# SyncE begins the next first-matrix pieces without waiting for half of the current second matrix

### What does this kernel compute?

```python
u = xb @ w1[e] + b1[e]                 # xb: the tokens of expert e, D = 1024; w1[e] is 1024 x 2048 (8 MB)
y = clamped_swiglu(u) @ w2[e] + b2[e]  # w2[e] is 1024 x 1024 (4 MB)
return y.astype(jnp.float32) * wt[:, None]
```

### What does the change do?

SyncE no longer waits for the piece `W2[1]` of expert `e - 2` to have landed before it issues the loads of the first matrix of expert `e`. The register that counted those arrivals goes too. The wait for each piece's room remains.

```diff
--- before.py
+++ after.py
@@ -500,13 +500,10 @@
                 sp.wait_ge(u_ps[1], f + 1)
                 apart(sp)
 
-            second_in = sp.alloc_register("sp_second_in")
-            sp.reg_mov(second_in, 0)
             with sp.Fori(1, E // 2) as pair:
                 for slot in range(2):
                     e = 2 * pair + slot
                     add_steps(bass.ds(e - 2, 1))
-                    sp.reg_add(second_in, second_in, 16)
                     load = steps_of(e)
                     expert = expert_at(e)
                     with sp.If(load > 0):
@@ -514,10 +511,6 @@
                         f = sp.snap(full, min_val=0, max_val=STEPS_MAX)
                         value = sp.snap(landed[slot], min_val=16, max_val=16 * E)
                         sp.reg_add(landed[slot], landed[slot], 16)
-                        other = sp.snap(second_in, min_val=16, max_val=16 * E)
-                        sp.wait_ge(w2_in[1], other)
-                        apart(sp)
-
                         for k in range(KT):
                             sp.wait_ge(w1_in[slot][k], value)
                             apart(sp)
```

### Where does the old version spend its time?

One profiled execution on the slowest core, in us unless ns is written; L12 is line 12 of the kernel. 1 busy time (PEld: TensorE's weight loads), 2 busy tenths in 40 slices (PEclk: granted clock), 3 DMA queues, 4 the chain that ended last, 5 costly groups with the idle time before them and its releaser, 6 DMA issues.

```text
span 1357.1 us, 28664 instructions
## 1 busy us (share of the span) xinstructions
PE 1203.8 (89%) x8787; PEld 429.6 (32%) x8788; DVE 464.0 (34%) x936; ACT 204.3 (15%) x459; POOL 281.1 (21%) x414
## 2 busy tenths in 40 slices
PE   4989997477999989997989998989999989998883
PEld 1433546322333323322323332323323323332231
DVE  3399545512223323231223322222232223222217
ACT  3124333000111101010111111111101111111111
POOL 3036001111122211221212221211122212221211
PEclk9989997698999999997989999999999999998986
DMA  9775515699857999999997999999167999999966
GB/s 337 295 282 223 216 71 217 257 407 419 330 239 290 419 421 405 383 419 419 420 419 302 391 420 420 369 418 420 33 272 316 418 421 386 383 419 420 418 259 273
DMA packets 80156, 462.95 MB, mean 341 GB/s; under 512 B 11922, under 2 KB 12066, under 8 KB 31488
## 3 DMA queue, kind: packets, MB, share of 16 engines
q1 hardware_dynamic: 52080, 314.72, 57.2%
q10 hardware_dynamic: 17568, 126.14, 22.6%
q0 software_dynamic: 10480, 21.71, 4.5%
HBM read 453.07 MB, written 16.91 MB: 346 GB/s over the span
## 4 chain that ended last, share of the span: by engine, by line
PE 66%; DMA 20%; DVE 7%; issue 4%; ACT 1%; ACTq 0%; POOL 0%; SPq 0%; POOLq 0%; DVEq 0%
PE bank L1610 31%; PE bank L1638 21%; DMA W<-in_expert_w 14%; PE bank L1518 4%; DMA OV<-h_rows,src_cur 2%; PE bank L1619 2%; DVE W L1033 2%; DMA W<-in_w_ada 2%; PE bank L1598 2%; PE bank L1469 2%; PE bank L1439 1%; PE bank L1682 1%; DMA W<-y_rows 1%; PE bank L1585 1%; PE bank L1401 1%
## 5 line engine op out<-in xcount | busy, mean ns | idle before, releaser
L1610 PE MATMUL bank<-W,OV 128*32 128x512 f32 x5056 | 562.0, 598 | 16.7 <-issue 16.7
L1638 PE MATMUL bank<-W,OV 128*32 128x512 f32 x2528 | 319.4, 642 | 45.8 <-DMA W<-in_expert_w 33.7
L1610 PEld LDWEIGHTS bank<-W,OV 128*32 128x32 f32 x5056 | 171.7, 111 | 382.6 <-issue 379.1
L1276 DVE TENSOR_TENSOR OV<-bank,OV 128x512 f32<-128x512 f32 x79 | 54.6, 691 | 373.8 <-PE bank L1610 340.4
L1289 DVE COPY OV<-bank 64x512 f32<-64x512 f32 x79 | 54.7, 693 | 299.2 <-PE bank L1638 297.0
L1638 PEld LDWEIGHTS bank<-W,OV 128*32 128x32 f32 x2528 | 78.1, 115 | 225.5 <-issue 166.4
L637 POOL DMA_INDIRECT OV<-h_rows,src_cur x102 | 103.9, 1019 | 59.9 <-POOL src_cur L632 43.3
L632 POOL COPY src_cur<-OV 128x2 int32 (+1 forms) x51 | 10.9, 215 | 404.6 <-PE bank L1598 404.6
L857 ACT ACTIVATE OV<-OV 128x256 f32<-128x256 f32 x79 | 35.4, 448 | 375.9 <-DVE OV L1278 369.3
L862 ACT ACTIVATE OV<-bank 128x256 f32<-128x256 f32 x98 | 37.6, 384 | 217.4 <-PE bank L1619 175.5
L1619 PE MATMUL bank<-ident,store 128*128 128x128 f32 x196 | 46.6, 320 | 19.9 <-DVE store L1284 14.8
(11 more groups left out here) (278 smaller groups left out, 748.4 us busy)
## 6 DMA issues: line engine op xcount, KB each, us to landing
W<-in_expert_w SPq DMA_DIRECT2D x252, 1024.0 KB, 4.8
W<-in_expert_w ACTq DMA_DIRECT2D x120, 1024.0 KB, 9.3
W<-in_w_ada SPq DMA_DIRECT2D x24, 1024.0 KB, 9.5
W<-y_rows SPq DMA_DIRECT2D x8, 1024.0 KB, 11.9
W<-in_w_in SPq DMA_DIRECT2D x2, 2048.0 KB, 12.3
W<-in_w_out SPq DMA_DIRECT2D x2, 2048.0 KB, 8.8
store<-in_x SPq DMA_DIRECT2D x4, 512.0 KB, 5.4
W<-in_w_in SPq DMA_DIRECT2D x2, 1024.0 KB, 16.1
```

The source lines that it names most:

```text
L1276: TTo(u_sb[:, hf, :], bank[hf][:, :], b1_cur, ALU.add).then_inc(u_ok[hf], 1)
L1610: last = mm(bank[hf][H * j:H * j + H, :], xT[:, hf, k % QM, H * (k // QM):H * (k // QM) + H], W1[:, slot, k, UW * j:UW * j + UW], start=(k ...
L1638: last = mm(bank[4 + hf][H * j:H * j + H, :], gT[:, hf, r, H * c:H * c + H], W2[:, c, r, HW * piece:HW * piece + HW], start=(c == 0), stop ...
```

### How fast was the old version?

| | |
|---|---|
| median of 3 runs | 1353.32 us (1350.18 to 1357.76) |
| the profiled execution | 1358.97 us, span 1357.1 us |
| TensorE matmuls busy | 1203.8 us (89%), granted clock 0.938 |
| DMA queues q1, q10 | 57.2% and 22.6% of 16 engines' span |
| stage 430 to 650 us | 220.00 us, PE busy 201.70, DMA share 1.00, 412 GB/s |
| stage 650 to 860 us | 210.00 us, PE busy 198.89, DMA share 0.96, 394 GB/s |
| stage 940 to 1080 us | 140.00 us, PE busy 135.46, DMA share 0.66, 265 GB/s |
| stage 1080 to 1270 us | 190.00 us, PE busy 178.28, DMA share 0.99, 407 GB/s |

### What was expected?

The prediction took TensorE and the DMA engines as nearly balanced in the expert stage (430 to 650 us). It summed 1353.3 plus about 1.5 us, called no change, and predicted 1355 us, range 1347 to 1367.

### What happened to the run time?

Change in run time: +1.6%.

The changed kernel takes 1375.31 us (median of 4 runs, 1371.23 to 1380.12) against 1354.18 us before on the same chips; the ratio is 1.0162 (95% interval 1.0121 to 1.0203). The profiled execution's span is 1375.6 us, 18.5 us over the 1357.1 us of before. In the changed kernel the `up` matmuls are L1603 and the `down` matmuls L1631.

A forecast was written before the change was run, and what follows sets the result against it.

The forecast's parts named there:

- That no bandwidth is lost while the wait holds: Expert stage: during SyncE's wait, the second matrix's pieces can fill the engines alone, so removing it hardly saves bandwidth.
- That q1 is not dry while SyncE waits, so that earlier loads only stand behind its backlog: Around 661 us: q1 still holds 50.7%; loads 3 to 5 us earlier take nothing from the second matrix.
- The price where q1 does run dry: At a handful of experts: second matrix's rate halves briefly, landing perhaps 2 us later; 0 to 10 us in all.
- That part comes back because the first matrix lands sooner: Where q1 runs dry: the sooner first matrix leaves a smaller backlog, partly returning the 0 to 10 us; no separate size.
- The opposite case: Most dense stretches: q1 dry, 14 waits each grow about 1.5 us, as many new; about 1375 us; slower by over 0.5%: 0.28.

### Why was the prediction wrong?

**The main cause.** Without the wait, the first-matrix loads take half of the bandwidth from the second matrix at the moment when a one-half expert needs it. Behind a large expert (4 to 9 halves of 32 rows) the first-matrix queue q1, SyncE's, has run empty. With the wait, the four pieces (4 MB) of the next expert's second matrix, on ScalarE's queue q10, then had nearly all the bandwidth (at expert 8, counted from 0 in the list, 98.2% over eight microseconds), and TensorE waited for none of them. Without it, SyncE starts its 8 MB 6.4 us sooner, the shares become 62.7% and 37.8%, and later pieces land 5.06 us apart, 1 MB at about 207 GB/s, half of the 420 that the engines move together. A one-half expert has only 10.9 us from its first `up` to its first `down` matmul, so TensorE stands. The six such experts took 30.0 us more in all, 23.1 us of it idle time of TensorE and 6.9 us slower matmuls. With the wait kept only for one-half experts the kernel took 1353.58 us (ratio 1.0006), with the wait kept only for the others 1369.65 us (1.0122), against 1375.31 us (1.0162) with none.

**That no bandwidth is lost while the wait holds: right.** Both kernels moved 3.4 MB in the same eight microseconds of expert 8. There was no gain to be had from filling idle engines there.

**That q1 is not dry while SyncE waits, so that earlier loads only stand behind its backlog: the step that failed.** It was read from one place, around 672 us, where the first-matrix queue held 50.7%, and taken for the stage. That place is an expert (12) in the middle of a dense run, where the DMA engines are never idle, and it did behave as said: its time was 30.9 us before and 30.6 after. A one-half expert in the same situation, expert 10, took 24.6 and 25.0 us, and its queues stood at 51.0% and 46.8% before and 50.9% and 46.8% after. But six others follow an expert with 4 to 9 halves, during which both first-matrix slots fill and the queue drains. Reading the queue shares just behind one of those would have shown it (1.9% for q1 from 552 to 560 us).

**The price where q1 does run dry, 2 us at each of a handful of experts and 0 to 10 us in all, of which the sum took 1.5: mis-sized.** The handful was right (six), the price per expert was 5.0 us on average (2.0 to 6.9), 30.0 us in all. A stall of two pieces costs what 1 MB takes at half rate for each, less what the matmuls of the piece ahead cover: 3.25 and 3.12 us at expert 8. TensorE's clock adds to it: the granted clock over that expert was 0.89 before and 0.84 after. Just before the first stall sixteen `down` matmuls took 1.92 us at a granted clock of 1.00 (2.4 GHz); the eight behind it took 1.94 us at 0.50 (1.2 GHz), and those behind the second 1.93 us. From the next expert's first `up` to its first `down` matmul it took 24.6 instead of 23.7 us. Before the change too the clock was granted at 0.65 to 0.71 in that expert's `down` pass, so the stalls are not the only thing that lowers it.

**That part comes back because the first matrix lands sooner: at some places.** Behind expert 8 nothing came back. The windows below (us, busy times and counts by engine, granted clock, DMA share, GB/s) run over experts 10 and 13 of the list, before,

```profile
600.00:624.50 24.50, 15.84 (x108) 3.91 (x104) 3.77 (x8) 1.96 (x5) 3.99 (x6) 0.74 1.02 421
...
692.00:749.40 57.40, 57.40 (x514) 18.98 (x514) 17.41 (x36) 6.86 (x18) 12.93 (x21) 1.00 0.83 334
```

and after.

```profile
608.40:633.40 25.00, 16.04 (x112) 3.92 (x108) 3.77 (x8) 1.96 (x5) 3.99 (x6) 0.79 1.01 420
...
700.20:757.50 57.30, 57.30 (x510) 18.91 (x510) 17.45 (x36) 6.86 (x18) 13.07 (x21) 1.00 0.70 283
```

The stall of expert 8 let the engines get 6.8 us, some 2.8 MB, ahead. At expert 10 the two queues still shared evenly, so its second matrix came no sooner. At the five-half expert 13, which is bound by TensorE, the slots were full earlier and the engines moved 283 GB/s instead of 334 over 57.3 us: 16.2 MB against 19.2, and the lead was spent as idle DMA time.

Elsewhere the early loads did pay. Expert 19, right behind a stalled one, took 27.0 instead of 29.6 us: its wait of 2.63 us for the second matrix is gone. Experts 27 to 29 took 6.6 us less together; with the wait kept only for larger experts they took 5.7 us less, and with it kept only for one-half experts they took 0.3 us more, so this goes with the loads behind one-half experts. The first four experts took 5.2 us less: TensorE stood 5.17 us between expert 1's last `down` and expert 2's first `up` matmul, and after the change it did not stand there. The profile names no releaser for that idle time. Against it, experts 5, 6, 15 and 16 took 3.0 us more in all. Leaving the wait out for the first four experts alone was not tried.

**The opposite case was named, and its number came out by luck.** The prediction gave about 1375 us if q1 is empty behind the wait in most of the dense stretches, from each of 14 waits of TensorE growing by 1.5 us and as many new ones. The direction and the halved rate were right. But the condition held at six experts only; the waits at experts 6, 10, 12, 16 and 23 changed by 0.3 us at most, and the number of waits went from 14 to 21. The six experts got nine new waits of 0.8 to 3.4 us, 21.8 us in all; with the slower matmuls, and less what came back elsewhere, that happened to make up the same sum.

**What the shares rest on.** With work in both, the queues shared about evenly (51.0 and 46.8%, 50.7 and 51.6%), and q10 had 97 to 100% when q1 was empty. The Trainium skill, page "DMA: Bandwidth & Descriptors", section "Queues, rings and completion order", says that each engine takes turns between the queue rows that it has work for; the trace agrees. That the loss is of shared bandwidth and not of issuing was shown by a run in which four of the early loads were cut to an eighth of their bytes: with more packets in q1 than in the changed kernel, the six `down` times (first to last `down` matmul) came to 26.1 us, against 51.5 with full loads and 25.1 before.

What stays open is why the kernel with the wait only behind larger experts came out some microseconds under the one with no wait. Their intervals overlap, and its times go with the granted clock: 1373.89 and 1374.02 us at 0.931, 1365.42 and 1363.09 us at 0.938 and 0.942, where the kernel with no wait had 0.929 to 0.934.

### What carries over to other kernels?

A wait that keeps one DMA queue back while the other fills the engines acts as a priority, and here it left no bandwidth unused; before removing it, ask which of the two transfers is needed next, and how much work hides it in the smallest case. Read the queue shares at each kind of place, above all just behind the large work items, where prefetch has run full and its queue is empty. A prefetch that gets ahead is worth only what is used before the next stretch that is bound by compute, where the buffers fill anyway: the lead of expert 8 was lost, that of expert 18 saved the next expert 2.6 us.

### What did the runs show of the hardware?

Two queues with 1 MB loads in both shared the 16 engines almost evenly, also where the loads of one were issued earlier, so 1 MB took 5.06 us; at the 420 GB/s that the engines moved it would take an estimated 2.5 us alone. A single queue filled them alone (98.2% and 100.0% at 425 GB/s in all). With loads of 128 KB in q1 its 260 packets carried 0.25 MB beside 374 packets and 2.67 MB of q10: small packets took few bytes from the other queue. And a wait of TensorE of 3.25 us was followed by eight matmuls in 1.94 us at a granted clock of 0.50, where sixteen took 1.92 us at 1.00 just before it.
